# Sums of squares of the first block's head norms from squares in two halves, in two fp32r passes, with rings of two tiles

**Profile.** The page is one execution under the profiler, slowest core; times in us unless marked ns, Lnnn a source line. Parts: engine busy times, 40 slices in busy tenths (PEclk is TensorE's granted clock), DMA queues, the critical chain, the costliest instruction groups (busy, mean ns, idle before and its releaser), DMA issues. The chain is left out here.

```text
span 3307.3 us, 47824 instructions
## 1 busy us (share of the span) xinstructions
PE 3194.6 (97%) x16443; PEld 2653.4 (80%) x16448; DVE 1792.0 (54%) x3751; ACT 1359.9 (41%) x2359; POOL 1293.2 (39%) x792
## 2 busy tenths in 40 slices
PE   7999999889999999999999998999999999999999
PEld 6877787789988888888888865578887875578887
DVE  6514335888958787777877468532211236632211
ACT  5234434247763333333333445432222436633222
POOL 2213354278852222222221324444444337634443
PEclk9999999999999999999999999999999989999999
DMA  5321233146679999999997421033333420033322
GB/s 126 85 74 33 77 108 91 51 138 219 223 283 349 319 327 320 331 315 332 316 323 268 115 55 45 14 90 95 96 93 92 130 64 1 22 88 98 99 86 80
DMA packets 453454, 501.87 MB, mean 152 GB/s; under 512 B 77360, under 2 KB 397808, under 8 KB 435392
## 3 DMA queue, kind: packets, MB, share of 16 engines
q1 hardware_dynamic: 429792, 363.05, 35.8%
q0 software_dynamic: 18432, 134.23, 11.1%
q10 hardware_dynamic: 5088, 2.75, 0.3%
HBM read 457.86 MB, written 38.80 MB: 150 GB/s over the span
## 5 line engine op out<-in xcount | busy, mean ns | idle before, releaser
L126 POOL TENSOR_TENSOR w_low<-w_ring,w_high 128x1024 fp32r<-128x1024 f32 (+2 forms) x316 | 749.3, 2375 | 1089.8 <-ACT w_high L121 1060.8
L137 PE MATMUL ps<-h_low,w_high 128*128 128x512 f32 (+1 forms) x2432 | 907.1, 373 | 28.5 <-PEq L678 17.3
L139 PE MATMUL ps<-h_high,w_low 128*128 128x512 f32 (+1 forms) x2432 | 898.8, 370 | 0.0
L138 PE MATMUL ps<-h_high,w_high 128*128 128x512 f32 (+1 forms) x2432 | 898.4, 369 | 0.0
L137 PEld LDWEIGHTS ps<-h_low,w_high 128*128 128x128 f32 x2432 | 461.4, 190 | 93.5 <-POOLq L663 16.1
L138 PEld LDWEIGHTS ps<-h_high,w_high 128*128 128x128 f32 x2432 | 461.4, 190 | 59.2 <-issue 1.2
L139 PEld LDWEIGHTS ps<-h_high,w_low 128*128 128x128 f32 x2432 | 460.7, 189 | 56.4
L121 ACT ACTIVATE w_high<-w_ring 128x1024 fp32r<-128x1024 f32 (+3 forms) x318 | 323.5, 1022 | 114.2 <-PE ps L139 97.2
L139 PE MATMUL ps<-v_high,weighed_low 128*128 128x512 f32 x768 | 300.7, 392 | 0.0
L138 PE MATMUL ps<-v_high,weighed_high 128*128 128x512 f32 x768 | 300.5, 391 | 0.0
L137 PE MATMUL ps<-v_low,weighed_high 128*128 128x512 f32 x768 | 299.6, 390 | 0.2 <-DVE v_low L126 0.2
(11 more groups left out here) (547 smaller groups left out, 5404.3 us busy)
## 6 DMA issues: line engine op xcount, KB each, us to landing
w_ring<-in_peer_uv_dram SPq DMA_DIRECT2D x128, 512.0 KB, 5.6
u_raw<-in_peer_uT_dram SPq DMA_DIRECT2D x78, 512.0 KB, 5.8
w_ring<-in_peer_uT_dram SPq DMA_DIRECT2D x50, 512.0 KB, 3.8
w_ring<-in_ffn_w_gate_dram SPq DMA_DIRECT2D x44, 512.0 KB, 3.7
w_ring<-in_ffn_w_up_dram SPq DMA_DIRECT2D x44, 512.0 KB, 3.7
w_ring<-in_w_in_dram SPq DMA_DIRECT2D x36, 512.0 KB, 3.7
w_ring<-in_ffn_w_down_dram SPq DMA_DIRECT2D x32, 448.0 KB, 3.2
peer_gates<-room SPq DMA_DIRECT2D x6, 2048.0 KB, 8.2
```

Source lines behind the costliest of these rows:

```text
L126: return eng.tensor_tensor(rounded(low), whole, high, ALU.subtract)
L137: nc.tensor.matmul(out, rounded(w_high), rounded(x_low), start=start, stop=False, **more)
L138: nc.tensor.matmul(out, rounded(w_high), rounded(x_high), start=False, stop=False, **more)
L139: return nc.tensor.matmul(out, rounded(w_low), rounded(x_high), start=False, stop=stop, **more)
```

**Timings so far.**

| what | us |
|---|---|
| three executions | 3301.84, 3302.05, 3308.74 |
| the profiled execution: its span | 3307.3 |
| its own time (the one of the three not shorter than the span) | 3308.74 |
| TensorE busy over the span | 3194.6 (97%) |
| VectorE, ScalarE, GpSimd busy | 1792.0, 1359.9, 1293.2 |
| the stretch 207 to 240 us: TensorE, VectorE, ScalarE, GpSimd busy | 33.00, 0.75, 15.97, 4.58 |

**Task.**

```python
def head_rms_norm(x, g):
    x32 = x.astype(jnp.float32)
    y = x32 * lax.rsqrt(jnp.mean(x32 * x32, axis=-1, keepdims=True) + EPS)
    return (y * g.astype(jnp.float32)).astype(x.dtype)

def forgetting_attention(q, k, v, f_logit, f_bias, q_g, k_g):
    ...
    q = head_rms_norm(q.reshape(bsz, seq, ATT_HEADS, HEAD_DIM), q_g).transpose(0, 2, 1, 3)
    k = head_rms_norm(k.reshape(bsz, seq, ATT_HEADS, HEAD_DIM), k_g).transpose(0, 2, 1, 3)
    v = v.reshape(bsz, seq, ATT_HEADS, HEAD_DIM).transpose(0, 2, 1, 3)
    log_f = jax.nn.log_sigmoid((f_logit + f_bias).astype(jnp.float32)).transpose(0, 2, 1)
    ...
```

**Patch.** Each tile of squares is written whole into one of two tiles (the buffers `sum_squares` and `rstd`, which are free at that time). ScalarE rounds it to a high half, VectorE subtracts that from the whole for a low half, and TensorE sums the two halves in two passes with fp32r operands. The rings of whole, high and low tiles hold two tiles each. VectorE's set-up of the gains and of the forget gate moves behind the eighth low half.

```diff
--- before.py
+++ after.py
@@ -1726,15 +1726,16 @@
 def head_norm_beside_rows(c, w, buf, gains, ahead, load_gains, spread_gains, forget, load_last):
 
     nc = c.nc
-    tiles, ring, low_at = buf.shape[1], 4, 32
+    tiles, ring, low_at = buf.shape[1], 2, 32
     with c.stage() as ctx:
-        squares = ctx.sbuf("squares", [P, ring, T])
+        whole = (c.sum_squares[:, :], c.rstd[:, :])
+        squares = Halves(*(ctx.sbuf(n, [P, ring, T]) for n in ("squares_high", "squares_low")))
         chosen = ctx.sbuf("chosen", [P, 2 * tiles - 1])
         spread = ctx.sbuf("spread", [low_at + tiles, tiles])
         rstd = c.rstd[0:tiles, :]
         parts = ctx.sbuf("parts", [low_at + tiles, T])
-        zeroed, set_up, squared, summed, rooted, inverted, high, split, widened, normed = (
-            ctx.sem(n) for n in ("zeroed", "set_up", "squared", "summed", "rooted", "inverted", "high", "split", "widened", "normed"))
+        zeroed, set_up, squared, squares_high, squares_low, summed, rooted, inverted, high, split, widened, normed = (
+            ctx.sem(n) for n in ("zeroed", "set_up", "squared", "squares_high", "squares_low", "summed", "rooted", "inverted", "high", "split", "widened", "normed"))
         units = TT * len(w.chunks)
         per = 2
         wide_from = tiles // per + 2
@@ -1743,16 +1744,28 @@
 
         def square(act, n):
             if n >= ring:
+                act.wait_ge(squares_low, n - ring + 1)
+            nc.scalar.activation(whole[n % ring], buf[:, n, :], ACT.Square).then_inc(squared, 1)
+
+        def square_high(act, n):
+            if n >= ring:
                 act.wait_ge(summed, n - ring + 1)
-            nc.scalar.activation(squares[:, n % ring, :], buf[:, n, :], ACT.Square).then_inc(squared, 1)
+            act.wait_ge(squared, n + 1)
+            high_half(nc, squares.high[:, n % ring, :], whole[n % ring]).then_inc(squares_high, 1)
+
+        def square_low(dve, n):
+            dve.wait_ge(squares_high, n + 1)
+            low_half(nc.vector, squares.low[:, n % ring, :], whole[n % ring], squares.high[:, n % ring, :]).then_inc(squares_low, 1)
 
         def pe_part(pe, unit):
             if unit == 0:
                 pe.wait_ge(set_up, 3)
             for n in range(unit * per, min((unit + 1) * per, tiles)):
-                pe.wait_ge(squared, n + 1)
-                nc.tensor.matmul(c.ps[0:tiles, 4, :], chosen[:, tiles - 1 - n:2 * tiles - 1 - n], squares[:, n % ring, :],
-                                 start=n == 0, stop=n == tiles - 1).then_inc(summed, 1)
+                pe.wait_ge(squares_low, n + 1)
+                for half in squares:
+                    mm = nc.tensor.matmul(c.ps[0:tiles, 4, :], rounded(chosen[:, tiles - 1 - n:2 * tiles - 1 - n]), rounded(half[:, n % ring, :]),
+                                          start=n == 0 and half is squares.high, stop=n == tiles - 1 and half is squares.low)
+                mm.then_inc(summed, 1)
             if unit >= wide_from:
                 for n in range((unit - wide_from) * per_wide, min((unit - wide_from + 1) * per_wide, tiles)):
                     if n == 0:
@@ -1766,11 +1779,16 @@
         def act_first(act):
             for n in range(ring):
                 square(act, n)
+            for n in range(ring):
+                square_high(act, n)
+                square(act, n + ring)
 
         def act_part(act, unit):
             for n in range(unit * per, min((unit + 1) * per, tiles)):
                 if n + ring < tiles:
-                    square(act, n + ring)
+                    square_high(act, n + ring)
+                if n + 2 * ring < tiles:
+                    square(act, n + 2 * ring)
                 if n == tiles - 1:
                     act.wait_ge(summed, tiles)
                     nc.scalar.activation(rstd, c.ps[0:tiles, 4, :], ACT.Sqrt, bias=c.eps[0:tiles, 0:1], scale=1.0 / P).then_inc(rooted, 1)
@@ -1791,8 +1809,11 @@
             v.memset(chosen[:, tiles - 1:tiles], 1.0).then_inc(set_up, 1)
             for at in (0, low_at):
                 v.tensor_copy(rounded(spread[at:at + tiles, :]), c.ident[at:at + tiles, at:at + tiles]).then_inc(set_up, 1)
-            spread_gains(dve)
-            forget.dve_first(dve, w.copied)
+            for n in range(tiles):
+                square_low(dve, n)
+                if n == tiles // 2 - 1:
+                    spread_gains(dve)
+                    forget.dve_first(dve, w.copied)
             dve.wait_ge(rooted, 1)
             v.reciprocal(rstd, rstd).then_inc(inverted, 1)
             dve.wait_ge(inverted, 1)
```

**Effect.** New time over old: 1.002, so close to no change.

The changed kernel took 3309.49 us in the median of 22 runs, against 3305.76 us for the kernel before in as many runs of the same comparison. The two medians alone stand in a ratio of 1.0011; over all the runs the ratio is put at 1.002, with a 95% interval from 1.0011 to 1.0028: slower by 3.6 to 9.3 us of some 3306.

The account below looks back on a forecast made before the run. The prediction took TensorE, running without a gap, to bound this stage. Its terms, 4.8 + 5 + 1.5 - 3, came to about +8 us, so 3310 us, in a range from 3305 to 3314.

Parts of the forecast that it names:

- The two large terms: In the v projection's units: 4.8 us lost at the first low halves, 5 us in the fifth unit.
- The two small ones: In the same stage: some 1.5 us added by the forget gate's logarithm, 3 us given back by units that shrink.
- the two likelier outcomes: For the whole kernel: slower by over 0.2%, chance 0.63, and within 0.2%, chance 0.32.
- The first unit: GpSimd's subtraction blocks VectorE's first low half, so TensorE resumes near 209.5 instead of 204.63: 4.8 us lost.
- The sixth unit, behind the weight split: Counted as fifth: ScalarE's 1.90 us weight split delays the ring, GpSimd's next subtraction blocks a low half: 5 us together.
- What the quicker units give back: Units with sums of squares shrink by 0.5 us for each of six or seven: 3 us in all.
- The logarithm: The forget gate's logarithm, 3.3 us of ScalarE, adds some 1.5 us to the stage.
- a unit shrinks only from 4.88 to about 4.4 us: A two-tile unit's chain of some 4.5 us outlasts TensorE's 3.8 us, limiting the gain to 0.5 us each.
- The prediction's own way to not slower: VectorE's subtraction unhindered beside GpSimd's: first unit loses 1.9 us, fifth about 2, near 3304 us; within 0.2% had chance 0.32.

**Why the prediction was right.**

A unit here is 24 products of the projection and then the sums of two heads, 4.88 us before the change. The forecast was 3310 us, 8 us slower: 4.8 us lost in the first unit, 5 us where ScalarE splits the next weight chunk, 1.5 us for the forget gate's logarithm on ScalarE, less 3 us from units that get quicker. Measured: 3309.49 us in the median, a ratio of 1.002 (1.0011 to 1.0028), and the stage of the projection 6.96 us longer. The two large terms held, in size and in mechanism. The two small ones held in part by luck: a lower clock, which the forecast did not count, stood in for what the logarithm and the longer chain did not cost. That the total came within 1 us is luck as well, since the forecast started from 3302.05 us for the kernel before, and the median of that kernel in the comparison was 3305.76 us. The ratio lies on the 0.2% that parted the two likelier outcomes, so it does not settle between them.

**The main cause is that GpSimd's subtraction shuts out VectorE's.** The new low halves are VectorE subtractions with two operands in SBUF. Twice one was issued while GpSimd ran its own 4.5 us subtraction of a weight chunk, also from two SBUF operands. These two took 3.56 and 4.33 us instead of 0.69 us, and TensorE, which had no gap in these units before, stood idle for 4.12 us each time. With the whole squares in PSUM instead of SBUF, and nothing else changed, all low halves took 0.69 us beside the same GpSimd instructions, and the stage fell from 90.94 to 83.72 us, to where it was before the change (83.98 us). The exclusion, with the clock that it costs (below), is worth 7.2 us, as much as the whole net loss.

The Trainium skill's page "SBUF — State Buffer", section "Who interferes with whom", states this rule: a VectorE instruction with two SBUF inputs contends with a GpSimd instruction that reads SBUF; the shared ports are an exclusive lock, and the order of issue decides which of the two blocks. The traces agree: both long low halves were issued behind GpSimd's instruction, which still took 4.52 us, and ended some 0.55 us behind its end. The same section has a VectorE instruction with at most one SBUF input, outside the modes in which it uses two ports, free of the contention; the 0.69 us with one operand in PSUM agrees.

**The first unit: forecast 4.8 us, measured 5.0** (4.87 to 9.89 us). **The sixth unit, behind the weight split: forecast 5 us, measured 5.0** (4.88 to 9.87 us). The prediction counted it as the fifth and added the split's 1.9 us on ScalarE to the low half that GpSimd blocks; both parts are there. With the exclusion taken away the sixth unit still took 5.82 us.

**What the quicker units give back: forecast 3 us over six or seven units, measured 2.9 us** over the second to fifth. This agreement is in part luck. The forecast had the chain of a tile through ScalarE and VectorE hold each unit at about 4.4 us. The third, fourth and fifth unit took 3.78, 3.92 and 4.16 us; with only the exclusion taken away four units took 4.08 to 4.10 us. The passes themselves give back 1.09 us for each unit and not 0.9: with two rounded passes alone, the low half left out and no hand-off, the eight units fell from 39.04 to 30.39 us, 8.7 us against the forecast 7.2, because f32 sums also cost at their borders, 0.21 us from the last product to the sums and 0.22 us behind the first product after them, where it is 0.12 us with fp32r. The second unit, at a lower clock, took back part of this.

**The logarithm: forecast 1.5 us. Its size was not isolated.** The last two units together took 9.72 us, some 1.5 us over the 4.1 us of a chain-bound unit each. But that agreement is mostly the clock: the products of the seventh unit took 4.22 us (236.72 to 240.94) instead of 2.86. In the last unit TensorE waited 0.48 us for a low half that stood behind the logarithm; this unit took 4.58 us, 0.8 us over the 3.79 us that a unit takes without waits. In the run with whole squares in PSUM and both high halves first, where the clock did not fall, the last unit was 0.56 us over the rest.

**What the prediction left out is the clock.** Behind each idle stretch of 4.12 us the granted clock was 0.50, 1.2 of 2.4 GHz, for 4.8 and 5.7 us, and the next unit's 24 products took 3.85 and 4.22 us instead of 2.86: 1.0 and 1.4 us more that no term of the sum held. The step that failed is small: "a unit shrinks only from 4.88 to about 4.4 us" holds for no unit. The one behind the first stall took 4.77 us, the one behind the second 5.14 us, and the three between 3.78 to 4.16 us.

The serial order on ScalarE is the second cost, not the first. With both high halves issued ahead of both next squares and the exclusion left in, the stage took 86.18 us, 4.8 us less than the change's; with both causes removed it took 77.38 us, 6.6 us less than before the change. The exclusion is the larger cost from either side: with the order already mended, taking it away brought 8.8 us (86.18 to 77.38), and with it already gone, the order brought 6.3 us (83.72 to 77.38). So the forecast gain of the passes exists; the change spends it, and nearly as much again, on waiting and on the lower clock. The prediction's own way to not slower, VectorE's subtraction unhindered beside GpSimd's, was put at 3304 us, some 2 us over before; the run that made it so had the stage 0.3 us under before. Larger rings were not tried, so whether they would hide either cost stays open.

**What to carry to other kernels.**

Before work is moved to VectorE, look at what GpSimd runs at that time: a subtraction of 0.69 us with two operands in SBUF took 3.56 and 4.33 us here, and with one operand in PSUM it took 0.69 us again. A ring of two that passes a tile through three engines leaves the order of instructions on each engine to decide how long the chain is; issue what only waits for earlier work ahead of what waits for the neighbour, which shortened the stage by 4.8 us here. And a stall of TensorE can cost more than its length: behind two idle stretches of 4.12 us the granted clock was 0.50, and the next 24 products took 1.0 and 1.4 us longer.

**What was not expected of the hardware.**

A shorter wait can cost the clock as well. With the whole squares in PSUM, TensorE waited 1.35 and 1.15 us in the first unit and the granted clock stayed at 1.00; after waits of 0.45 and 1.24 us in the sixth unit it fell, although the engine was already busy again, with the products that started at 226.74. The windows of that run (stretch, length, busy time of TensorE, its weight loads, VectorE, ScalarE and GpSimd, then granted clock, DMA share and GB/s):

```profile
204.60:207.40 2.80, 2.80 (x25) 2.80 (x24) 0.69 (x1) 2.04 (x6) 0.00 (x0) 1.00 0.74 219
...
224.40:226.70 2.30, 1.06 (x4) 0.40 (x5) 0.69 (x1) 1.54 (x3) 2.30 (x1) 1.00 0.00 0
226.80:228.80 2.00, 2.00 (x13) 2.00 (x12) 0.69 (x1) 1.24 (x4) 0.72 (x1) 0.59 0.03 2
228.80:231.00 2.20, 2.20 (x14) 2.20 (x14) 0.69 (x1) 1.44 (x4) 0.00 (x0) 0.60 0.92 168
```

The 24 products behind it took 4.37 us (226.74 to 231.11) instead of 2.86. So 1.7 us of waiting cost 1.5 us more. Yet a longer wait cost nothing behind it: with both high halves first and the whole squares in SBUF, TensorE waited 2.59 us in the sixth unit, the granted clock stayed at 1.00, and the seventh unit took 3.79 us. What decides whether a short wait lowers the clock, these runs do not show.

The exclusion also held for a tiny VectorE instruction with a single tensor operand in SBUF: the set-up of the gains on 128x8 elements took 1.78 us beside GpSimd before the change, and 0.17 us with GpSimd idle after it. So the exclusion is not limited to two operands in SBUF; why it held here, no run shows.
